# The last FFN block's down product made plainly, in a three-layer network on one core

## The diff under test

The last block's four down slabs become `last` slabs, split like an up slab into four entries and multiplied plainly: two output tiles x 4 feature tiles x 3 x 2 halves, 48 matmuls. The even output tile goes to banks 4-5, the odd one to 6-7, and one 128x1024 add each brings it into `H`. The last block's tokens are split whole (`UH7`, `UL7`), without sums. The shared sums of the other seven blocks are added to `H` ahead of the last block's third and fourth up tile. The loads of `pj_kept` are issued earlier, into the part of the token operands that is free by then, and gate slabs take the place in the ring that their entry says (`weight_part`), no longer the parity of their number.

```diff
-FFN_ORDER += [("down", FFN_BLOCKS - 1, _s) for _s in range(4)]
+FFN_ORDER += [("last", FFN_BLOCKS - 1, _s) for _s in range(4)]
...
-for _n in range(N_PLE, NSLAB):
+for _n in range(N_PLE - 4, NSLAB):
     ENTRY[_n] = len(ENTRY_OWNER)
     ENTRY_OWNER += [(_n, None)] * 4
...
+        UH7, _ = place(xh_at + half_at, "ffn_last_u_hi", [P, 4, TOK], F32R)
+        UL7, _ = place(xl_at + half_at, "ffn_last_u_lo", [P, 4, TOK], F32R)
...
+            def last_down(q):
+                n = FFN_AT["last", FFN_BLOCKS - 1, q]
+                e0, taken = ENTRY[n], 10 * (FFN_BLOCKS - 1)
+                pe.wait_ge(s_w_ready, 4 * (n + 1))
+                pe.wait_ge(s_dr, DOWN_ADDS + max(2 * q - 1, 0))
+                turns = [(e, t) for e in range(2) for t in range(4)]
+                if q == 0:
+                    turns = [(e, t) for e in range(2) for t in (0, 2, 1)] + [(0, 3), (1, 3)]
+                for e, t in turns:
+                    first, last = t == 0, t == 3
+                    if q == 0 and e == 0:
+                        s_ul.wait(pe, taken + [0, 2, 1, 3].index(t) + 1)
+                    if q and e and first:
+                        pe.wait_ge(s_dr, DOWN_ADDS + 2 * q)
...
+                            mm = nc.tensor.matmul(PS[:, 4 + 2 * e + half, :], ring(wt, e0 + k // 2, k % 2), a[:, t, half * HB:(half + 1) * HB],
...
+            tokens_freed(FFN_BLOCKS - 1)
+            last_hi(0)
+            last_hi(1)
+            for a in range(2):
+                act.dma_start(PJ[a][:, :, :], pj_kept[4 * a:4 * a + 4, :, :].rearrange("k p t -> p k t")).then_inc(s_pl, 16)
+            up_square(c + 2)
+            last_hi(2)
...
-            for j in range(4):
-                act.dma_start(PJ[j // 2][:, j % 2 * 2:j % 2 * 2 + 2, :],
-                              pj_kept[2 * j:2 * j + 2, :, :].rearrange("k p t -> p k t")).then_inc(s_h2[j], 16)
...
-                    if last and j == 6:
-                        dve.wait_ge(s_dr, product_turn(b, s, 6))
-                        for h in (h22, h12, h21):
-                            v.tensor_tensor(h, h, shared, ALU.add).then_inc(s_dv.sem, 1)
...
+            last_lo(0)
+            last_lo(1)
+            shared_added(0)
+            shared_added(1)
+            s_ul.wait(dve, 10 * (FFN_BLOCKS - 1) + 1)
+            up_tile(c + 2)
+            last_lo(2)
+            shared_added(2)
+            shared_added(3)
+            s_ul.wait(dve, 10 * (FFN_BLOCKS - 1) + 2)
+            up_tile(c + 3)
+            last_lo(3)
...
             for q in range(4):
-                down_added(FFN_BLOCKS - 1, q, (FFN_BLOCKS - 1, q + 1) if q < 3 else None)
+                last_even(q)
                 if q:
-                    last_tile(2 * q - 2)
                     last_tile(2 * q - 1)
-            last_tile(KT - 2)
+                last_odd(q)
+                last_tile(2 * q)
             last_tile(KT - 1)
```

More of the change, by code:

```diff
@@ L186 @@
 for _key in FFN_ORDER:
+    if _key[0] == "last":
+        break
     _n, _size = FFN_AT[_key], 4 if _key[0] == "up" else 7
@@ L190 @@
     _freed += _size - 1
-for _n in range(N_PLE, NSLAB):
+for _n in range(N_PLE - 4, NSLAB):
     ENTRY[_n] = len(ENTRY_OWNER)
     ENTRY_OWNER += [(_n, None)] * 4
-assert ENTRY[N_PLE] % RING == 0 and N_FFN % 2 == 0
+assert all(ENTRY[_n] % 4 == 0 for _n in range(N_PLE - 4, NSLAB))
+DOWN_ADDS = 28 * (FFN_BLOCKS - 1)
+LAST_FREED = _freed
 BANK = {1: 4, 2: 4, 6: 5, 5: 6, 3: 6, 7: 7, 4: 7}
@@ L711, in _ @@
             for kind, b, q in FFN_ORDER:
-                if kind == "up":
+                if kind == "down":
+                    down_slab(b, q)
+                else:
                     plain_slab(FFN_AT[kind, b, q])
-                else:
-                    down_slab(b, q)
             for n in range(N_PLE, NSLAB):
@@ L1459, in down @@
                     mm.then_inc(s_we.sem if i < 6 else s_slab, 1)
+            def last_down(q):
[12 more added lines that the diff above has]
+                        pe.wait_ge(s_dr, DOWN_ADDS + 2 * q)
+                    k = 4 * e + t
+                    for wt, a in ((w_hi, UH7), (w_hi, UL7), (w_lo, UH7)):
+                        for half in range(2):
+                            mm = nc.tensor.matmul(PS[:, 4 + 2 * e + half, :], ring(wt, e0 + k // 2, k % 2), a[:, t, half * HB:(half + 1) * HB],
+                                                  start=(first and wt is w_hi and a is UH7), stop=(last and wt is w_lo))
+                    if last:
+                        mm.then_inc(s_slab if e else s_we.sem, 1)
             for kind, b, q in FFN_ORDER:
@@ L1463, in _ @@
                     up(b, q)
+                elif kind == "down":
+                    down(b, q)
                 else:
-                    down(b, q)
+                    last_down(q)
             for k in range(KT - 2):
@@ L2126, in lower_hi @@
                 nc.scalar.activation(UH[:, 3, i, :], UL_f[:, 3, i, :], ACT.Copy).then_inc(s_uh.sem, 1)
-            for b in range(FFN_BLOCKS):
+            for b in range(FFN_BLOCKS - 1):
                 up_square(4 * b)
@@ L2948, in down_added @@
             def down_added(b, s, ahead=None):
[L2949 to L2955, removed]
+                n, d = FFN_AT["down", b, s], 4 * b + s
+                into = {1: SHARED[:, s, :], 6: SHARED[:, s, :], 5: H[:, 2 * s + 1, HB:TOK], 7: H[:, 2 * s + 1, HB:TOK],
+                        2: H[:, 2 * s, 0:HB], 3: H[:, 2 * s, HB:TOK], 4: H[:, 2 * s + 1, 0:HB]}
+                for i, j in enumerate(SEVEN):
                     dst, src = into[j], PS[:, BANK[j], :]
@@ L2995, in _ @@
                 lower_split(b, 1)
+            b, c = FFN_BLOCKS - 1, 4 * (FFN_BLOCKS - 1)
+            up_tile(c)
+            weight_sums(b - 1, 0)
+            up_tile(c + 1)
+            for q in range(4):
+                down_added(b - 1, q, (b - 1, q + 1) if q < 3 else None)
+            last_lo(0)
[10 more added lines that the diff above has]
+            last_lo(3)
             for e in range(2):
@@ L3014, in gated @@
                 dve.wait_ge(s_sg, c + 1)
-                if half == 0 and k % 2 == 0:
-                    dve.wait_ge(s_h2[k // 2], 48 if k >= 2 else 32)
+                if c == 0:
+                    dve.wait_ge(s_pl, 48)
                 v.tensor_tensor(g, g, PJ[k // 4][:, k % 4, cols_], ALU.mult).then_inc(s_gj, 1)
```

49 lines of the change are left out of this document (35 added, 14 removed).

## The computation

```
m = rmsnorm(h, g_mlp)
h = h + square(relu(m @ w_up)) @ w_down        # w_up 1024 x 4096, w_down 4096 x 1024
gate = sigmoid(rmsnorm(h, g_ple) @ w_ple_gate)
h = h + gate * (p @ w_ple_proj)
return rmsnorm(h, g_final)
```

## The kernel as it stood

| what | value |
|---|---|
| median of three runs | 2742.58 us (2741.37 to 2744.68) |
| the profiled execution | 2743.15 us |
| its span, first to last instruction | 2741.4 us |
| mean granted clock of TensorE, as a share of full | 0.993 |
| PE busy | 2648.2 us, 97% of the span |
| DVE, ACT, POOL busy | 1739.9, 942.1, 1163.0 us |
| chain of work that ended last | PE 79%, DVE 13%, ACT 4% |

### One profiled run, no edit

How to read it: one execution, slowest core, us unless ns; L and a number is a source line. 1 busy time by engine, 2 the same in 40 slices (tenths; PEclk the granted TensorE clock), 3 DMA queues, 4 the chain that set the end, 5 groups by cost and what they waited for, 6 DMA issues and landing times.

```text
span 2741.4 us, 32304 instructions
## 1 busy us (share of the span) xinstructions
PE 2648.2 (97%) x12370; PEld 2117.0 (77%) x12370; DVE 1739.9 (63%) x2137; ACT 942.1 (34%) x1214; POOL 1163.0 (42%) x1446
## 2 busy tenths in 40 slices
PE   8999999999999999999999999999999999999888
PEld 7877877687887887887666777767888888888766
DVE  6636663778758658659766565675355555655666
ACT  3538870422212212212346666574211111111232
POOL 4633435431431432432422222214565566665653
PEclk9999999999999999999999999999999999999999
DMA  3110003210110110110230000002111111111122
GB/s 134 51 46 32 24 25 109 64 47 19 47 47 16 47 47 16 47 47 20 89 115 31 24 31 24 31 24 92 54 47 47 55 54 55 54 51 50 39 108 77
DMA packets 39969, 139.37 MB, mean 51 GB/s; under 512 B 4432, under 2 KB 4560, under 8 KB 39824
## 3 DMA queue, kind: packets, MB, share of 16 engines
q1 hardware_dynamic: 31392, 110.11, 12.1%
q10 hardware_dynamic: 8432, 27.26, 2.7%
HBM read 124.77 MB, written 12.58 MB: 50 GB/s over the span
## 4 chain that ended last, share of the span: by engine, by line
PE 79%; DVE 13%; ACT 4%; issue 2%; POOL 1%; ACTq 0%; DVEq 0%; POOLq 0%
PE PS L752 36%; PE PS L1430 13%; PE PS L1456 10%; PE PS L989 2%; PE PS L1082 2%; PE PS L1123 2%; PE PS L888 1%; PE PS L1308 1%; PE PS L1325 1%; PE PS L1347 1%; PE PS L902 1%; PE PS L1125 1%; PE PS L1029 1%; DVE ssd_x L2554 1%; ACT mla_p L1631 1%
## 5 line engine op out<-in xcount | busy, mean ns | idle before, releaser
L603 POOL CAST w_hi<-w_stage 128x1024 fp32r<-128x1024 f32 x130 | 143.7, 1105 | 1118.3 <-PE PS L752 761.0
L606 POOL TENSOR_TENSOR w_lo<-w_stage,w_hi 128x256 fp32r<-128x256 f32 x520 | 503.4, 998 | 10.4
L752 PE MATMUL PS<-XH,w_hi 128*128 128x512 f32 x1216 | 384.7, 397 | 8.4 <-DVE XL L2473 2.9
L752 PE MATMUL PS<-XL,w_hi 128*128 128x512 f32 x1216 | 375.5, 390 | 0.0
L752 PE MATMUL PS<-XH,w_lo 128*128 128x512 f32 x1216 | 375.0, 390 | 0.0
L752 PEld LDWEIGHTS PS<-XH,w_hi 128*128 128x128 f32 x1216 | 222.5, 188 | 62.0 <-issue 10.7
L752 PEld LDWEIGHTS PS<-XL,w_hi 128*128 128x128 f32 x1216 | 228.4, 188 | 48.8
L752 PEld LDWEIGHTS PS<-XH,w_lo 128*128 128x128 f32 x1216 | 228.2, 188 | 48.5
L677 POOL TENSOR_TENSOR w_lo<-w_stage,w_hi 128x256 fp32r<-128x256 f32 x256 | 217.6, 856 | 0.0
L1456 PE MATMUL PS<-ffn_u_hi,w_hi 128*128 128x512 f32 x448 | 177.7, 397 | 16.6 <-DVE H L2968 9.6
L673 POOL CAST w_hi<-w_stage 128x256 fp32r<-128x256 f32 x256 | 120.6, 473 | 166.4 <-PE PS L1430 99.9
(11 more groups left out here) (449 smaller groups left out, 5656.0 us busy)
## 6 DMA issues: line engine op xcount, KB each, us to landing
w_stage<-w SPq DMA_DIRECT2D x202, 512.0 KB, 3.3
H<-x_t ACTq DMA_DIRECT2D x8, 512.0 KB, 8.0
pj_kept<-ple_proj_tiles ACTq DMA_DIRECT2D x8, 512.0 KB, 2.6
h_kept<-H ACTq DMA_DIRECT2D x8, 512.0 KB, 3.4
H<-h_kept ACTq DMA_DIRECT2D x4, 1024.0 KB, 4.9
out_t<-out_tiles SPq DMA_DIRECT2D x16, 256.0 KB, 2.1
x_again<-x_t ACTq DMA_DIRECT2D x12, 256.0 KB, 2.8
ple_proj_a<-pj_kept ACTq DMA_DIRECT2D x2, 1024.0 KB, 6.1
```

The source lines that it names most:

```text
L603: nc.gpsimd.tensor_copy(w_hi[:, slot, :, :], w_stage[:, slot, :, :]).then_inc(s_w_hi, 1)
L606: nc.gpsimd.tensor_tensor(w_lo[:, slot, k:k + 2, :], w_stage[:, slot, k:k + 2, :], w_hi[:, slot, k:k + 2, :].bitcast(F32), ALU.subtract).t ...
L752: mm = nc.tensor.matmul(outs[:, half, :], wt[:, slot, k, :], a[:, k - first, half * HB:(half + 1) * HB], start=(k == whole[0] and wt is w_ ...
```

## Measured

The edit saved 0.67% of the run time.

| | before | after |
|---|---|---|
| median of the runs, us | 2742.69 (2741.37 to 2746.17, 5 runs) | 2722.70 (2722.55 to 2730.12, 5 runs) |
| ratio after / before | | 0.9933, 95% interval 0.9918 to 0.9948 |
| profiled execution, us (span) | 2743.15 (2741.4) | 2722.69 (2720.9) |

The change makes the kernel 20.0 us faster by the medians; 2723.1 had been predicted. Part 1 of the page of after answers to the earlier trace rows: PE's busy time hardly moves, and DVE loses 26.5 us.

What follows compares the result with a forecast made beforehand. PE bounds the kernel as a whole, but a chain between engines bounds the last down stage. Products 19.1, minus handoff 0.2, plus stage end 0.6 give 19.5 us less: 2723.1 us from the median 2742.58, range 2720.5 to 2728.

Steps and rivals of the forecast that it cites:

- What bounds the stage: Last down stage: no engine bounds it, a chain between engines does; 16.6 us of waits, 7.9 us of low clock.
- Products: Last down stage: 192 plain matmuls in 43.5 us replace 168 with waits and low clock in 62.6; 19.1 us less.
- First bank handoff: After slab 0, PE gets the even tile's bank pair slightly late: 0.2 us, ends 0 and 0.5.
- Weights: POOL's split of a slab into four entries, from slab 2 through two gate slabs: 8.9 us, covered by 10.88.
- rival A: Weights come late for slabs 2, 3 and the first two gate slabs: 3 to 6.4 us, 2726 to 2729.5; chance 0.08.
- Shared adds: Twelve adds moved to DVE's gaps before up tiles 30 and 31, six taking 5.3 us per gap; nothing moves.
- Loads: Gate stage loads issued before up tile 30 instead of after the last tile: zero at both places.
- End of the stage: First gate slab no longer waits for raw_lo of tile 7 and takes 10.9 us: 0.6 us less.
- Behind the stage: After the first gate slab to the end, 95.5 us: same order, moves up as a block.
- Sum: Whole kernel: 19.1 - 0.2 + 0.6 = 19.5 us less.
- B: DVE becomes the bound at every bank pair; stage lasts eight times DVE's half, time about 2748; chance 0.02.
- C: Stage shrinks but time doesn't, as something later is tied to an absolute time: 2742.6; chance 0.02.

Runs made afterwards that it cites:

- the kernel with the better order: Changed kernel with slab 0's turns reordered so the even output tile ends after 36 instead of 42 matmuls: 2724.57 us (one run), later 2723.89 us (5 runs).
- the first experiment: Changed kernel with the twelve shared adds put back into the last down stage, three ahead of each slab's even-tile add: 2724.70 us, ratio 0.993.

## Afterwards

### Why the prediction was right

- **What bounds the stage.** The reading of the earlier trace rows, a chain between PE and DVE with no full engine, holds: without the shared adds, and with nothing else changed, the old stage fell by 12.1 us, and its clock rose. One reading is off in size: of the 7.9 us put down to the low clock, the starts of PE's matmuls give 7.1; the other 0.8 are the modelled ends of the five matmuls ahead of the waits. Both go with the change, so the sum is untouched.
- **Products, 19.1 us.** 62.6 to 43.5 was forecast, 62.61 to 43.90 measured, of which 0.38 is the handoff; the kernel with the better order has the 43.52.
- **First bank handoff, 0.2 us (0 to 0.5).** 0.38 measured (the pause of 0.28 and 0.10 in the pair behind it): within the ends, but nearly twice the 0.2, and gone when the even tile ends earlier. The other handoffs were costed at nothing, and two runs put more work into them (three shared adds a slab, one add a half) without loss. The half of 3.95 us is 3.97 in the last slab (2614.55 to 2618.52).
- **Weights, 8.9 us of 10.88.** Sized on the safe side: 6.2 us for the first gate slab, 5.2 (2581.63 to 2586.86) for slab 2, and 8.2 for the longest, the second gate slab. The wait that rival A describes exists: the run with eight more subtractions a slab shows it.
- **Shared adds, 5.3 us a gap.** 4.64 measured. The forecast of "nothing moves" holds with 2.35 and 1.65 us to spare. The rule of the Trainium skill that spoke against the place stands in "SBUF — State Buffer", "Who interferes with whom": such an add and a GpSimd instruction that reads SBUF exclude each other. The rows below agree with it in kind (a cast of 0.40 us took 0.84 beside the adds), but the price that the prediction worked out by it for DVE was far too high. Three shared adds with POOL idle took 1.89 us in the first experiment (2577.02 to 2578.91), so six would take about 3.8 (an estimate): the splits cost DVE some 0.9 us a gap, not 4.6. POOL paid more: 1.2 and 1.4 us over the casts and subtractions of the two gaps. A cast and a subtraction of the same split, in after beside the shared adds, and in the first experiment, where DVE idled there:

```profile
2554.36 0.84 POOL L682 CAST w_hi<-w_stage 128x256 fp32r<-128x256 f32 x1 [1.17 <-PE PS L1437]
2555.17 1.18 POOL L686 TENSOR_TENSOR w_lo<-w_stage,w_hi 128x256 fp32r<-128x256 f32 x1
```

```profile
2556.05 0.40 POOL L682 CAST w_hi<-w_stage 128x256 fp32r<-128x256 f32 x1 [1.17 <-PE PS L1437]
2556.42 0.73 POOL L686 TENSOR_TENSOR w_lo<-w_stage,w_hi 128x256 fp32r<-128x256 f32 x1
```

  Each is about 0.45 us longer, and POOL had that time.
- **Loads, zero.** Zero, though they took 13.8 us and not 10.8.
- **End of the stage, 0.6 us.** 0.60: 11.49 to 10.89. The last `raw_lo` is done at 2620.19, 5.8 us after the first gate product (5.4 had been worked out), and PE wants it after 9.52.
- **Behind the stage, nothing.** 0.14 us longer, less than this stretch differs between the runs that leave it alone (95.5 to 96.5 us).
- **Sum, 19.5 us.** 19.31 in the stretch, less 0.14 behind it: 19.17. The profiled total fell by 20.46, because this run of after reached the stage 1.33 us earlier; the prediction had no term for that and could not have one. In the second timing of the changed kernel the median fell by 19.55 us. So the mechanism and the sum are borne out by the stretch; that the median of after came within 0.4 us of the forecast is partly luck, since its five runs spread from 2722.55 to 2730.12.
- **Rivals.** A and B fall for this kernel, but both are real in the runs that add work. B's price was wrong: "eight times DVE's half" leaves out the lead. Halves of 6.5 us on the mean (2585.72 to 2624.80 is six of them) would by that make a stage of 52 us; with two more adds a half it was 45.3 to the first gate product, and 4.0 us were lost in all. C falls: the time followed the stage.

### What to carry to other kernels

Ask who stands behind an instruction before you price it: the same twelve adds cost 12.1 us where a PSUM bank waited for them, and nothing where the bank was wanted half a slab later. Seven products with shared sums save 12.5% of the matmuls (168 for 192), but here their joining adds stood between PE and its next bank, and the plain eight were faster; compare the whole chain per bank, not one engine's work. In the other seven blocks, which have no such adds and other work on PE in between, seven products cost PE no wait: of the whole run of before, the page has 16.6 us of idle time at L1456, all of it in the earlier trace rows. When a total moves by a tenth of a per cent between runs, measure the stretch between two events of the program: for two kernels, each traced twice, it repeated within 0.01 us, where totals spread over several us.

### What the runs showed of the hardware that was not expected

DVE and POOL slow each other, and unevenly. A POOL cast of 128x256 takes 0.40 us alone, 0.84 beside the shared adds, and 1.40 beside `raw_lo` (2605.16 above, while `raw_lo` ran from 2604.81 to 2606.29). With more POOL subtractions in the same gap, six shared adds went from 4.64 to 6.26 us:

```profile
2571.07 6.26 DVE L3023 TENSOR_TENSOR H<-H,ffn_shared 128x512 f32<-128x512 f32 x6
2577.25 1.21 DVE L2957 SCALAR_TENSOR_TENSOR ffn_t<-PS,root 128x1024 f32<-128x1024 f32 x1
```

There the evacuation of the up tile has no idle time before it any more: the 1.65 us of cover were used up by contention alone.

PE's clock after a wait also differed by the wait. In the run with more POOL work PE came back from 1.93 us at full rate (0.57 us for the first pair of matmuls, 0.45 to 0.47 for the next ones) and from 4.80 us at 0.85 per pair, the lower of its two levels, until 2621.3. So the longer wait cost more than its own length, here some 2.1 us (five pairs at 0.82 to 1.02 us instead of 0.45), while behind the two shorter pauses, 1.93 and 0.28 us, only the first pair took 0.10 to 0.12 us longer.
